# An attention output product as three fp32r products of split halves, with ten dots of the adaptive modulation moved to the second block

### What is the reference?

```python
# first block
attn = mla_group(...)            # 8 heads, 1024 wide
rec  = rglru_group(...)          # 1024 wide
mixed = concatenate([rms_norm(attn, attn_out_norm_g), rms_norm(rec, rec_out_norm_g)], axis=-1)
x = x + mixed @ w_out            # 256x2048 @ 2048x2048: the product that the change touches
x = x + peer_ffn(rms_norm(x, ffn_norm_g), ...)   # top-k search, then gathered rows of two tables

# second block, for layer 0 and 1
def ada_params(cond, w, b):
    mod = silu(cond) @ w + b     # 2048 -> 6144, for the token condition and the context condition
    return split(mod, 3, axis=-1)
sh_l, sc_l, g_l = ada_params(c, ada_w[layer], ada_b[layer])
sh_c, sc_c, g_c = ada_params(c_ctx, ada_w[layer], ada_b[layer])
xm_l = x_lat * (1 + sc_l) + sh_l ; xm_c = x_ctx * (1 + sc_c) + sh_c
... projections of xm_l and xm_c, mixers, output products
```

### What was edited?

The attention half of chunk 0 and all of chunks 1 to 3 of `w_out` become three fp32r products each. ScalarE casts the weight pieces and the mixed activations to their high halves; GpSimd takes the low halves of the activations and of the weights of chunks 1 to 3, VectorE those of chunk 0. The low half of a weight overwrites its ring buffer. Sets of modulation rows loaded for the first block go from 42 to 32, all dual now; ten others (not dual) are read through the ring in the second block: one more at `l_q` chunk 0, two more at `l_q` chunk 1 and at `l_k` chunk 0, one more at `l_k` chunk 1, two more at `l_g`, one more each in chunks 2 and 3 of `w_even`.

```diff
-ADA_SEQ = [(0, _k, True) for _k in range(16)] + [(0, _k, False) for _k in range(32, 40)]
-ADA_SEQ += [(0, _k, True) for _k in range(16, 32)] + [(0, _k, False) for _k in range(40, 48)]
+ADA_SEQ = [(0, _k, True) for _k in range(32)] + [(0, _k, False) for _k in range(32, 48)]
 ADA_SEQ += [(1, _k, False) for _k in range(48)]
-ADA_FIRST = {"in": 8, "in_x0": 4, "in_x1": 2, "conv": 2, "rope0": 1, "rope1": 3, "rope2": 4,
-             "w_out0": 4, "w_out1": 4, "w_out2": 4, "w_out3": 4, "search": 2}
+ADA_FIRST = {"in": 8, "in_x0": 4, "in_x1": 2, "conv": 2, "rope0": 1, "rope1": 2, "rope2": 3,
+             "w_out0": 3, "w_out1": 3, "w_out2": 2, "w_out3": 2, "search": 0}
...
-ADA_AT["l_q", 0] = (0, 0, 0, 2)
+ADA_AT["l_q", 0] = (0, 0, 0, 3)
 for _step in (("l_q", 1), ("l_k", 0), ("l_k", 1)):
-    ADA_AT[_step] = (1, 1, 1, 0)
+    ADA_AT[_step] = (1, 1, 1, 1)
 ADA_AT["l_v", 0] = ADA_AT["l_v", 1] = (1, 1, 1, 1)
-ADA_AT["l_g", 0] = (3,)
+ADA_AT["l_g", 0] = (5,)
+ADA_AT["l_q", 1] = ADA_AT["l_k", 0] = (1, 1, 1, 2)
 ADA_AT["l_u", 1] = (0, 0, 0, 4)
 for _c in range(4):
-    ADA_AT["w_even", _c] = ((0, 0, 1, 1), (1, 1, 1, 1), (1, 1, 1, 0), (1, 1, 1, 0))[_c]
+    ADA_AT["w_even", _c] = ((0, 0, 1, 1), (1, 1, 1, 1), (1, 1, 1, 1), (1, 1, 1, 1))[_c]
...
+            for c in range(1, 4):                         # GpSimd
+                for j in range(8):
+                    if (c, j) in ADA_AHEAD:
+                        n = ADA_HALF + ADA_AHEAD[c, j]
+                        ada_loads(n, n + 1)
+                    whole_, hi, lo = out_piece(c, j)
+                    pool.wait_ge(sem("hi_ready"), plan.piece["w_out", c, j] + 1)
+                    nc.gpsimd.tensor_tensor(lo, whole_, hi, ALU.subtract).then_inc(sem("lo_pool"), 1)
...
+            def out_split(c, s):                          # TensorE
+                for j in (2 * s, 2 * s + 1):
+                    _, whi, wlo = out_piece(c, j)
...
+                    pe.wait_ge(sem("lo_" + eng), count)
+                    for kk in range(2):
+                        k, cols_ = 2 * j + kk, slice(512 * kk, 512 * kk + 512)
+                        pe.wait_ge(sem("mix_lo"), max(k - 6, 1))
+                        for tt in range(TT):
+                            hi, lo = (mixed(part, k)[:, tt * P:(tt + 1) * P] for part in (mix_hi, mix_lo))
+                            for b, (lhs, rhs) in enumerate(((hi, whi), (hi, wlo), (lo, whi))):
+                                m = nc.tensor.matmul(out_units[name, 2 * c + tt], lhs, rhs[:, cols_],
...
-                    slot_of("w_out", c, s)
-                    out_part(c, s)
+                    out_split(c, s)
...
             wait_unit(act, ("pv", 2 * NH - 1))            # ScalarE
...
+            mix_high(NH)
...
+            out_hi(0, 6)
+            out_hi(0, 7)
+            wait_unit(act, ("ss", 0))
             act.dma_start(GF, t["ffn_g"].to_broadcast([P, D])).then_inc(sem("search_loaded"), 16)
...
+            for c in range(1, 4):
+                for j in range(4):
+                    out_hi(c, j)
+                f_squares(c - 1)
+                for j in range(4, 8):
+                    out_hi(c, j)
+                evac_T("fT", ht, scale=lambda k: column("ffn_g", k), units=(2 * c - 2,))
+            f_squares(3)
...
+            for j in range(4, 8):                         # VectorE
+                whole_, hi, lo = out_piece(0, j)
+                dve.wait_ge(sem("hi_ready"), plan.piece["w_out", 0, j] + 1)
+                TT_(lo, whole_, hi, ALU.subtract).then_inc(sem("lo_dve"), 1)
```

More of the change, by code:

```diff
@@ L102, in row_slot @@
     return (n - NINE_ROWS + FIRST_PLACES) % ROWS
-ADA_SEQ = [(0, _k, True) for _k in range(16)] + [(0, _k, False) for _k in range(32, 40)]
-ADA_SEQ += [(0, _k, True) for _k in range(16, 32)] + [(0, _k, False) for _k in range(40, 48)]
+ADA_SEQ = [(0, _k, True) for _k in range(32)] + [(0, _k, False) for _k in range(32, 48)]
 ADA_SEQ += [(1, _k, False) for _k in range(48)]
-ADA_FIRST = {"in": 8, "in_x0": 4, "in_x1": 2, "conv": 2, "rope0": 1, "rope1": 3, "rope2": 4,
-             "w_out0": 4, "w_out1": 4, "w_out2": 4, "w_out3": 4, "search": 2}
+ADA_FIRST = {"in": 8, "in_x0": 4, "in_x1": 2, "conv": 2, "rope0": 1, "rope1": 2, "rope2": 3,
+             "w_out0": 3, "w_out1": 3, "w_out2": 2, "w_out3": 2, "search": 0}
 ADA_PLACE = [("early", "xn0", "xn1", "x0", "x1")[_n % 5] for _n in range(16)]
-ADA_PLACE += [("early", "xn0", "xn1")[_n % 3] for _n in range(8)]
-ADA_PLACE += [("early", "xc", "xn0", "xn1")[_n % 4] for _n in range(18)]
+ADA_PLACE += [("early", "xn0", "xn1")[_n % 3] for _n in range(6)]
+ADA_HALF = len(ADA_PLACE)
+ADA_PLACE += [("early", "xc", "xn0", "xn1")[_n % 4] for _n in range(10)]
+ADA_AHEAD = {(1, 6): 4, (2, 0): 5, (2, 2): 6, (2, 4): 7, (2, 6): 8, (3, 0): 9}
 ADA_LAT = len(ADA_PLACE)
 ADA_AT = {}
-ADA_AT["l_q", 0] = (0, 0, 0, 2)
+ADA_AT["l_q", 0] = (0, 0, 0, 3)
 for _step in (("l_q", 1), ("l_k", 0), ("l_k", 1)):
-    ADA_AT[_step] = (1, 1, 1, 0)
+    ADA_AT[_step] = (1, 1, 1, 1)
 ADA_AT["l_v", 0] = ADA_AT["l_v", 1] = (1, 1, 1, 1)
-ADA_AT["l_g", 0] = (3,)
+ADA_AT["l_g", 0] = (5,)
+ADA_AT["l_q", 1] = ADA_AT["l_k", 0] = (1, 1, 1, 2)
 ADA_AT["l_u", 1] = (0, 0, 0, 4)
 for _c in range(4):
-    ADA_AT["w_even", _c] = ((0, 0, 1, 1), (1, 1, 1, 1), (1, 1, 1, 0), (1, 1, 1, 0))[_c]
+    ADA_AT["w_even", _c] = ((0, 0, 1, 1), (1, 1, 1, 1), (1, 1, 1, 1), (1, 1, 1, 1))[_c]
 for _c in range(1, 9):
@@ L149, in lo_engine @@
 def lo_engine(name, c, j):
+    if name == "w_out":
+        return "pool" if c else "dve"
     if name in LO_POOL or (name, c) == LAT[0] and j < AHEAD:
@@ L233, in out_slots @@
             self.loads.append(("w_out", c, s, 2048))
-            if s % 2 == 0:
+            last = self.unit[("w_out_r", "w_out_a")[s // 2], 2 * c + 1]
+            if (c, s) >= (0, 2):
+                for j in (2 * s, 2 * s + 1):
+                    eng = lo_engine("w_out", c, j)
+                    self.piece["w_out", c, j] = len(self.piece)
+                    self.lo[eng] += 1
+                    self.piece_lo.append((eng, self.lo[eng]))
+                    if j % 4 < 3:
+                        self.piece_used += 1
+                        self.piece_release.append(("piece", self.piece_used))
+                    else:
+                        self.piece_release.append(("unit", last))
+            if s % 2:
+                self.release.append((self.full(last),))
+            elif (c, s) >= (0, 2):
+                self.release.append((("piece_used", self.piece_used),))
+            else:
                 self.used += 1
                 self.release.append((("slot_used", self.used),))
-            else:
-                self.release.append((self.full(self.unit[("w_out_r", "w_out_a")[s // 2], 2 * c + 1]),))
     def dense_slots(self):
@@ L433, in over, with over_at @@
                 .ap().rearrange("p (k s) -> p k s", k=KD)
+        def over_at(name, words, n):
+            return nc.alloc_sbuf_tensor_at(name, [P, n], F32R, offset=base + 4 * words).ap()
         HI = over("hi", 4096)
@@ L518, in build, with mixed, out_piece @@
         SCALED = [w(8216 + P * i, P) for i in range(TT)]
+        FSS_JUNK = w(14368, 512)
+        def mixed(parts, k):
+            n = S * (k % 8)
+            return parts[k // 8][:, n:n + S]
+        OUT_HI = over_at("out_hi", 12288 + 15512, PIECES * 1024)
+        mix_hi = [over_at("mix_hi0", 4096 + 2048, 2048), over_at("mix_hi1", 12288 + 8216, 2048)]
+        mix_lo = [over_at("mix_lo0", 12288 + 6168, 2048), over_at("mix_lo1", 12288 + 10264, 2048)]
+        ring_lo = nc.alloc_sbuf_tensor_at("ring_lo", [P, RING * 2048], F32R, offset=ring_base).ap()
+        def out_piece(c, j):
+            n, slot = plan.piece["w_out", c, j], plan.slot["w_out", c, j // 2]
+            at, to = 2048 * (slot % RING) + 1024 * (j % 2), 1024 * (n % PIECES)
+            return ring[:, at:at + 1024], OUT_HI[:, to:to + 1024], ring_lo[:, at:at + 1024]
         PQ = w(0, 4096).rearrange("p (k s) -> p k s", k=KD)
@@ L522, in build @@
         SS = w(6144, 4096).rearrange("p (t k n) -> p t k n", t=TT, k=16)
-        GF = w(10240, 2048)
+        GF = w(12320, 2048)
         V16 = w(10240, 64).rearrange("p (h a n) -> p h a n", h=2, a=2)
@@ L738, in ada_loads @@
                         wait_unit(pool, ("xT", 7))
-                    if name in ("xn0", "xn1") and n >= 24:
+                    if name in ("xn0", "xn1") and n >= ADA_HALF:
                         wait_unit(pool, ("score", 2 * NH - 1))
@@ L745, in _ @@
             pool.wait_ge(sem("x_loaded1"), 16)
-            ada_loads(0, 25)
+            ada_loads(0, ADA_HALF + 1)
             pool.wait_ge(sem("rec_out"), 2)
-            ada_loads(25, ADA_LAT)
+            ada_loads(ADA_HALF + 1, ADA_HALF + 2)
+            pool.wait_ge(sem("rec_sq"), 2)
+            pool.wait_ge(sem("mix_hi"), 1)
+            nc.gpsimd.tensor_tensor(mix_lo[0], MIX[:, 0:8, :].rearrange("p k s -> p (k s)"), mix_hi[0], ALU.subtract)\
+                .then_inc(sem("mix_lo"), 1)
```

(84 more changed lines are left out.)

### Where does the old version spend its time?

One profiled execution on the slowest core, in us unless ns is written; L12 is line 12 of the kernel. 1 busy time (PEld: TensorE's weight loads), 2 busy tenths in 40 slices (PEclk: granted clock), 3 DMA queues, 4 the chain that ended last, 5 costly groups with the idle time before them and its releaser, 6 DMA issues.

```text
span 2616.3 us, 23133 instructions
## 1 busy us (share of the span) xinstructions
PE 2164.5 (83%) x8406; PEld 1472.8 (56%) x8406; DVE 2060.7 (79%) x2582; ACT 679.9 (26%) x1149; POOL 1131.0 (43%) x641
## 2 busy tenths in 40 slices
PE   8999999896004666778787888799999999999997
PEld 5877558655001222344443333379778887788886
DVE  6886797988997997687886777789865689777666
ACT  2054110100000000332540000133524444544343
POOL 0000003555586678767887776730255640000000
PEclk9999999898557888888779989899999999999999
DMA  9663879999999999999999999978843458777552
GB/s 377 263 263 129 331 290 375 387 421 422 407 422 421 397 408 420 420 417 407 359 310 404 393 387 370 386 290 310 321 188 129 172 204 349 292 293 289 192 202 104
DMA packets 126977, 845.16 MB, mean 323 GB/s; under 512 B 22507, under 2 KB 23019, under 8 KB 25195
## 3 DMA queue, kind: packets, MB, share of 16 engines
q0 software_dynamic: 79776, 513.13, 49.1%
q1 hardware_dynamic: 43344, 308.04, 30.9%
q10 hardware_dynamic: 3744, 22.52, 2.2%
HBM read 909.36 MB, written 2.10 MB: 348 GB/s over the span
## 4 chain that ended last, share of the span: by engine, by line
PE 46%; DMA 18%; DVE 16%; POOL 12%; issue 7%; ACT 1%; DVEq 0%; POOLq 0%; ACTq 0%; SPq 0%
PE psum L903 23%; DMA W<-in_peer_v,HT 7%; PE psum L1021 4%; DMA W<-in_peer_u,W 4%; POOL W L785 4%; POOL W L783 4%; DVE W L2450 3%; PE psum L859 3%; PE psum L1186 3%; PE psum L835 3%; POOL early_rows L783 3%; DMA early_rows<-in_peer_v,HT 3%; DVE early_rows L2450 2%; DMA early_rows<-in_peer_u,W 2%; DVE X L2592 2%
## 5 line engine op out<-in xcount | busy, mean ns | idle before, releaser
L1186 PE MATMUL psum<-W,HT 128*128 128x512 f32 x536 | 299.2, 711 | 311.0 <-ACT HT L1683 175.5
L903 PE MATMUL psum<-split,hi 128*128 128x512 f32 x1664 | 514.7, 390 | 3.1 <-DVE split L2102 3.1
L2450 DVE CUSTOM_DVE_ANT_0 W<-W,XN 128x2048 f32<-128x2048 f32 x148 | 335.1, 2290 | 73.3 <-DMA W<-in_peer_u,W 70.9
L1476 ACT ACTIVATE split<-ring 128x1024 fp32r<-128x1024 f32 x272 | 282.6, 1057 | 409.1 <-PE psum L903 290.3
L1186 PEld LDWEIGHTS psum<-W,HT 128*128 128x128 f32 x536 | 117.5, 228 | 479.9 <-issue 471.8
L785 POOL DMA_INDIRECT W<-in_peer_v,HT x173 | 317.3, 1834 | 91.4 <-issue 49.0
L903 PEld LDWEIGHTS psum<-split,hi 128*128 128x128 f32 x1664 | 311.6, 188 | 68.7 <-issue 3.2
L2102 DVE TENSOR_TENSOR split<-ring,split 128x1024 fp32r<-128x1024 f32 x206 | 247.0, 1224 | 124.1 <-ACT split L1476 123.1
L783 POOL DMA_INDIRECT W<-in_peer_u,W x148 | 249.2, 1684 | 179.4 <-DVE W L2450 71.1
L2592 DVE SCALAR_TENSOR_TENSOR X<-W,X 128x2048 f32<-128x2048 f32 x106 | 251.7, 2375 | 67.6 <-DMA W<-in_peer_v,HT 64.8
L2450 DVE CUSTOM_DVE_ANT_0 early_rows<-early_rows,XN 128x2048 f32<-128x2048 f32 x108 | 244.6, 2290 | 50.4 <-DMA early_rows<-in_peer_u,W 49.3
(11 more groups left out here) (409 smaller groups left out, 3582.6 us busy)
## 6 DMA issues: line engine op xcount, KB each, us to landing
ring<-in_ada SPq DMA_DIRECT2D x54, 1024.0 KB, 5.9
ring<-in_odd SPq DMA_DIRECT2D x48, 1024.0 KB, 6.0
ring<-in_peer_v SPq DMA_DIRECT2D x24, 1024.0 KB, 9.4
XN<-in_ada POOLq DMA_DIRECT2D x19, 1024.0 KB, 7.0
ring<-in_w_out SPq DMA_DIRECT2D x16, 1024.0 KB, 6.4
ring<-in_pq SPq DMA_DIRECT2D x16, 1024.0 KB, 9.6
ring<-in_c_v SPq DMA_DIRECT2D x16, 1024.0 KB, 9.5
ring<-in_c_k SPq DMA_DIRECT2D x16, 1024.0 KB, 7.3
```

Source lines behind the costliest of these rows:

```text
L903: m = nc.tensor.matmul(dst, lhs, rhs, start=(k == 0 and b == 0 and not (features and i % 2)), stop=(k == KD - 1 and b == 2 and not (featur ...
L1186: m = nc.tensor.matmul(o[0][c], DIAG[n % DIAGS], row[:, 512 * c:512 * c + 512], start=(n == 0), stop=False)
L1476: A(split[:, 2048 * (n % PIECES):2048 * (n % PIECES) + 1024], ring[:, at:at + 1024], ACT.Copy)\
L2450: V.tensor_tensor_reduce(out=row, in0=row, in1=xn3[:, tt, :], scale=1.0, scalar=0.0, op0=ALU.mult, op1=ALU.add, accum_out=PACT[:, c:c + 1])\
```

### How fast was the old version?

| | |
|---|---|
| median of 3 runs | 2619.73 us (2617.78 to 2621.02) |
| the profiled execution's own time | 2618.13 us |
| its span | 2616.3 us |
| TensorE matmul busy | 2164.5 us (83%) |
| VectorE busy | 2060.7 us (79%) |
| ScalarE busy | 679.9 us (26%) |
| GpSimd busy | 1131.0 us (43%) |
| mean granted TensorE clock | 0.915 |

### Did it help?

New time over old: 1.013, so slower.

The changed kernel takes 2652.76 us (median of 4 runs, 2651.21 to 2653.38) against 2618.76 us before: 1.013 of the time before, 95% interval 1.0113 to 1.0148. It is 34 us slower, where 5 us slower was forecast and the range ended at 2637 us. The profiled execution took 2652.81 us, its span is 2651.0 us.

The account below looks back on a forecast made before the run. TensorE was taken to bound the first block's output product, VectorE the second block's first projections and gate step. Some 14 us lost there less about 9 us gained made 5 us slower: 2625 us, range 2609 to 2637.

Parts of the forecast that it names:

- the first block was to gain 9 us: First block: about 9 us gained from the split output product, after the late starts and delays ahead of attention.
- The saving of TensorE: Output product, 227 to 373 us: three and a half chunks at 5.65 us less each give back 19.8 us.
- 24 pieces at 2.40 us, 58 us beside about 65 us of products: Output product: GpSimd makes the low halves of chunks 1 to 3 in 58 us, beside about 65 us of products.
- The 5 us taken off for the starts: Output product: 5 us lost to chunk 1's wait for chunk 0's sum of squares, then a cast and a subtraction.
- Dots ahead of attention: First block ahead of attention: VectorE gets three more dots, about 6 us of which delay it.
- The gathers only shift: Behind the first block: the gathers only shift in time.
- The eight dots in the first projections and the gate step: Second block, where VectorE is the chain: eight of ten dots, 18.8 us less idle time, cost some 14 us.
- The idle time that was taken off: Second block's first projections and gate step: VectorE idles 2.98 us, subtracted from the 18.8 us of dots.
- The two dots in that block's output product: Second block's output product: the two dots placed there hide, at no cost.

### Why was the prediction wrong?

The direction was right and the size was not: 34 us slower, not 5. The direction came right through the second block alone: the first block was to gain 9 us and lost 17. The main cause of the outcome is that VectorE and GpSimd shut each other out in the output-product stage: about 21 of the 34 us hang on that. The rest is the price of the dots moved to the second block, which cost 20 us by themselves, less the little that the split product pays back without the collisions.

- **The saving of TensorE** (27.47 us for a chunk in fp32, 21.82 us as three fp32r products). This held where TensorE is fed: the first 48 products run from 276.55 to 287.72 us, 0.23 us each, as forecast.
- **"24 pieces at 2.40 us, 58 us beside about 65 us of products": this is the step that failed.** Each price was taken from a stretch in which the other engine hardly met it, and then both were put side by side. Together the subtractions took 71.0 us instead of 57.6 us, the 20 dots 74.8 us instead of 47 us, and four small instructions of the norm factor 9.1 us instead of 0.7 us. The first block, with a forecast gain of 9 us, made the gathers start 16.8 us later. With sums of one operand in place of the dots the kernel took 2637.91 us, 14.9 us less; with GpSimd also held behind the norm factor 2631.64 us, 21.1 us less. Against the kernel before in the same rounds, the changed kernel is 34.0 us slower and these two 20.9 and 13.4 us. A little over 1 us of the difference is the sums' shorter length (20 x 0.07 us).

  One collision stands in both runs still: the 3.02 us instead of 0.29 us of an attention instruction beside the first GpSimd subtraction, on the chain of waits. In the trace before, the subtraction on GpSimd had a maximum of 4439 ns beside its median of 2401 ns, and the long one started while a dot ran that took 3.10 us: the collision was in it, and only the median was used.
- **The 5 us taken off for the starts** were too little as well. With these collisions gone the split product pays back 5 to 6 us (2631.64 us against 2636.93 us for the moved dots alone; 13.4 against 19.9 us above the kernel before), where 19.8 less 5 us, 14.8 us, were forecast for it. In the traces of these two runs its products start 3.4 us later than with the dots alone (277.01 instead of 273.58 us), and TensorE then stands 7.54 us ahead of chunk 1, waiting for the first low half from GpSimd; 3.2 us of that go with holding GpSimd back. So the late start and the first wait come to some 8 us without the holding back. The 336 products take 80.3 us instead of 76.4 us, about 2 us of it at a lower clock behind that wait (0.54 granted from 299.4 to 303.5 us).
- **Dots ahead of attention**, forecast as three that delay it by about 6 us: the traces have four more (44 instead of 40), and the first output products start at 230.16 us instead of 227.51 us, 2.7 us.
- **The gathers only shift.** In the changed kernel they do: they start 16.8 us later, and the second block starts 16.9 us later. With the dots alone, a shift of 2.3 us at the first gathers is 0.1 us at the second block (1729.6 us instead of 1729.5).
- **The eight dots in the first projections and the gate step**, forecast at 14 us: between the start of the second block and its mixer the delay grows from 16.9 to 30.8 us, by 13.9 us, and by 13.3 us with the dots alone. The size was right and the reason in part. Before, the chain of waits there runs through 57.87 us of TensorE's products until 1797.6 us and through VectorE's work only then; after, it runs through VectorE's dots and subtractions from 1762.7 us on. The idle time that was taken off came from a single slot; that it came near the measured sum is in part luck.
- **The two dots in that block's output product**, forecast to hide: this step failed too. They cost 4.6 us (30.8 to 35.4 us of delay; 4.5 us with the dots alone). Before, the chain runs through one stretch of 42.25 us of products there:

```profile
2177.98 42.25 PE psum L903 x180
```

  After, it goes piece by piece through subtractions, dots and loads. In the chain of waits after, in that stage:

```profile
2214.78 7.19 DMA ring<-in_w_even
...
2225.44 2.26 DVE ring L2207
...
2241.18 6.82 DMA ring<-in_ada
2248.02 2.35 DVE ring L2207
```

A row set there takes one of four ring buffers until VectorE has used it, so a dot also holds back the weights behind it; only VectorE's time was counted in the prediction. This is read from the chain, and no run separates the buffer from VectorE's time. The dots alone, with the fp32 product kept, took 2636.93 us against 2617.06 us, so this half of the loss stands by itself.

What stays open is how the stage would run with true dots and no collisions, since the sums leave out the product with the condition. The waits of programs in order were tried as another cause of the loss: ScalarE's squares moved behind its casts gained nothing, with the collisions (2659.33 us) or without most of them (2635.78 against 2631.64 us). Low halves on VectorE instead of GpSimd did not save it either (2668.09 us), since TensorE then waited 34.3 us for pieces behind dots; no other placement was measured.

The Trainium skill bears on this in "SBUF — State Buffer", section "Who interferes with whom": "A DVE instruction with two SBUF inputs contends with a GpSimd instruction that reads SBUF", and a `tensor_reduce` on this chip never does. The traces agree on both: the dots took 4.4 us and more beside subtractions, the sums 2.28 us beside the same ones.

### What carries over to other kernels?

Work that goes to GpSimd beside a busy VectorE is not free of it: price both engines together, from a stretch where both run, and look at the maximum of a row beside its median (here 4.44 beside 2.40 us). If the pair collides, instructions of another form may not: here sums over one SBUF operand and adds with one operand in PSUM kept their length. One operand is not enough by itself, as `tensor_scalar` instructions on 128 x 4 elements took 2.2 to 2.3 us instead of 0.17 us. The short instructions of the chain can also be done before GpSimd starts (some 6 us here for one wait). A dot or any other side job that streams through a shared ring costs its engine's time and a buffer, so on a stage whose loads already come just in time it does not hide.

### What did the runs show of the hardware that had not been expected?

How long the loser waits is not one instruction of the other engine. Dots and subtractions mostly alternate, one of each in about 4.4 us; but one dot of the changed kernel stood through the rest of eight subtractions in a row and took 17.18 us, while GpSimd ran at its free pace (18.87 us for eight, 2.36 us each). With ScalarE's squares moved behind its casts, the same eight subtractions alternated with dots and took 30.49 us:

```profile
358.54 30.49 POOL L807 TENSOR_TENSOR ring_lo<-ring,out_hi 128x1024 fp32r<-128x1024 f32 x8
```

A small instruction of the norm factor in that kernel took 5.26 us, through two subtractions. What decides between the two ways was not settled.

The waits cost TensorE its clock as well. Three windows of the changed kernel (length, then busy time of PE, PEld, DVE, ACT and POOL, then granted clock, DMA share and GB/s):

```profile
302.00:308.00 6.00, 6.00 (x27) 4.81 (x27) 5.58 (x15) 0.00 (x0) 0.29 (x1) 1.00 0.49 178
309.00:316.50 7.50, 0.00 (x0) 0.00 (x0) 7.09 (x7) 5.23 (x8) 2.77 (x1) 0.75 0.41 140
317.00:322.00 5.00, 5.00 (x12) 3.93 (x13) 1.87 (x2) 0.00 (x0) 4.98 (x3) 0.50 0.00 0
```

TensorE stood for 8.44 us until 316.97 us, waiting for a GpSimd piece; then it ran at the lower level (0.50 granted, 1.2 GHz), with products 0.43 us apart instead of 0.23 us, until about 322.7 us, some 13 products at 0.2 us more each, 2.6 us. Behind the first wait of 4.21 us, which ended at 295.54 us, it was the same for some 8 products (0.50 granted from 296.0 to 298.5 us).
